# Second mixers' loop: where scores, transposes and values stand among the products of the gates

## The chip, the cores and the metric

The kernel runs on one core of one Trainium2 chip. The metric is the device time of one execution in microseconds, median of three runs. The granted TensorE clock is 1.000 on the mean of the whole execution, the upper one of its two levels (2.4 GHz).

## The reference, cut to what matters

Two blocks run one after the other on 256 tokens of width 1024; each has two layers of FFN, mixer, FFN. The change concerns the mixer of the second block (`hybrid_mixer`), which runs twice, once per layer:

```python
o_a = stick_breaking_attention(...)                     # 4 heads
o_b = nsa_attention(...)                                # 8 heads: compressed, selected, window branch
o_c = dsa_attention(...)                                # 4 heads, the 64 keys of the index
g_a, g_b, g_c = jnp.split(jax.nn.sigmoid(h @ w_gate), 3, axis=-1)
merged = g_a * (o_a @ w_br_a) + g_b * (o_b @ w_br_b) + g_c * (o_c @ w_br_c)
return merged @ w_out
```

`h @ w_gate` is 256x1024 by 1024x3072: 24 products for 128 columns each, called gates 0 to 23. They need nothing of the attention, so they are interleaved with it. With 256 tokens the selected branch sees every block, so it is an attention over all causal keys.

## The kernel before, in words

**Two parts of a weight.** All weights come from HBM in float32 as slots of three chunks; a slot's first two chunks are its front, the third its back. ScalarE rounds a part to float32r (`w_hi`, line 105), VectorE subtracts that from the raw one (`w_lo`, `rest`, line 130: "the low of a part"). A product is then hi x hi + hi x lo + lo x hi. A gate (`gate`, `project`) has 8 chunks of the contraction: first 16 matmuls on the high weights (lines 1110 and 1111), then a wait for the low of its part, then 8 matmuls on the low weights (line 1117). `project` takes a callback `between`, which issues work between these two.

**The loop.** It has steps 0 to 20 over 20 jobs, one pair of heads and one half of the queries (i = 0 or 1) for one branch each. At step s TensorE issues, for the jobs:

- S(s), `scores(s)`: the scores of job s (line 1943 where i = 0, line 1948 where i = 1)
- T(s-2), `turn(s-2)`: the transposes of the probabilities of job s-2 (line 1898)
- G(s), `gate(s + 4)`: H(s), the 16 matmuls on the high weights, and L(s), the 8 on the low ones. At step 2 the transposes of the compressed branch (line 1908) stand between H(2) and L(2)
- V, `values` of two jobs, behind the gate of every odd step from 3 on (lines 1923 and 1931)

Steps 18 to 20 differ (`GATE_SPLIT`, `LAST_STEP`): step 18 has the scores of job 19 inside its gate, step 19 has no gate, step 20 has the last transposes inside its gate.

**The other engines, each in its written order.** VectorE at step s: the mask of job s, M(s) (line 226, needs S(s)); the scaling of job s-1's probabilities (line 2495, releases T(s-1)); at even steps from 4 on the copies of the values; a round of the top-64 search (lines 2422 to 2431); last the low of a weight part, if one is due at this step (`BACK_AT`, `FRONT_AT`, line 130). ScalarE at step s: the copy of T(s-2) (line 2137), the exponentials of job s (line 2154, need M(s)), the rounding of a later part (line 105), the copy of gate s (line 2012, needs L(s)).

**Which low is needed where.** The low made in VectorE's step s is needed by L(s+1):

- step 1 (back), 2 (front); 4 (back), 5 (front); 7 (back), 8 (front); 10 (back), 11 (front); 13 (back), 14 (front); 16 (back), 17 (front)
- L(s) for s = 1, 4, 7, ... works on the second chunk of a front and has no wait of its own

SP's queue issues the loads of the raw slots; a load waits only for the low of the part that was in its buffer.

Of the kernel before, what the change touches and what calls it, by code (L numbers as in the profile page):

```python
# [1097 lines left out]
def project(s, w, base, slot0, q, out, xn=None, between=None):  # L1098

    nc, pe = s.nc, s.nc.tensor  # L1100
    slot, c = slot0 + q // 3, q % 3
    hi, lo = w.parts(slot, c)
    if c != 1:
        pe.wait_ge(w.hi_done[c // 2], base + slot + 1)
    for k in range(KD):
        if xn is not None and k % 2 == 0:
            mark, layer = xn
            mark.need(pe, layer, "xn_ready", k // 2 + 1)
        part = hi[:, k * P:(k + 1) * P]
        nc.tensor.matmul(out, part, s.nl[:, k], start=k == 0, stop=False)  # L1110
        nc.tensor.matmul(out, part, s.nh[:, k], start=False, stop=False)  # L1111
    if between is not None:
        between()
    if c != 1:
        pe.wait_ge(w.split[c // 2], base + slot + 3)
    for k in range(KD):
        last = nc.tensor.matmul(out, lo[:, k * P:(k + 1) * P], s.nh[:, k], start=False,  # L1117
                                stop=k == KD - 1)
    w.taken(last, c)
# [415 lines left out]
VALUES_AT = {(job | 1) + 2 if job < len(JOBS) - 2 else len(JOBS): job for job in range(0, len(JOBS), 2)}  # L1535
LAST_STEP = len(JOBS)
# [8 lines left out]
def out_bank(s, job):  # L1545

    return s.pa[job // (len(JOBS) - 2)]

GATE_AT = dict(zip(list(range(18)) + [19, 20], range(4, GATES)))
# [5 lines left out]
GATE_SPLIT = len(JOBS) - 2  # L1555
# [106 lines left out]
def mix2_tensor(s, m, mark, w, base, slot0, n, layer):  # L1662
    nc, pe = s.nc, s.nc.tensor

    def need(name, k):
        mark.need(pe, layer, name, k)

    def gate(g, between=None):

        if g < 2:  # L1670
            need("dm_ready", 3 + g)
        else:
            need("gate_ready", g - 1)
        if g == 0:
            need("ikT_ready", 1)
        project(s, w, base, slot0, P2_GATE[g], s.pj[g % 2][:, 0:T], between=between)
# [213 lines left out]
    def turn(job):  # L1890
        i = JOBS[job][1]
        need("probs_ready", job + 1)
        if job >= 1:
            need("probsT_ready", job)
        for e in range(2):
            for kc in range(i + 1):
                j = e * (i + 1) + kc
                last = nc.tensor.transpose(s.py[2][:, j * P:(j + 1) * P],
                                           m.scs[job % 3][:, j * P:(j + 1) * P], s.ident[:])
        mark.inc(last, "probsT_done")  # L1900
# [11 lines left out]
    def values(job0):  # L1912
        pair = job0 // 2
        if pair == 0:
            need("cs_ready", 1)
            need("pcT_ready", 1)
        else:
            need("o_ready", pair)
        for job in (job0, job0 + 1):
            p, i, br = JOBS[job]  # L1920
            out = out_bank(s, job0)[:, (job % 2 if br == 3 else 0) * P:][:, 0:P]
            if br == 1:
                nc.tensor.matmul(out, m.vbd[:, 2 * p:2 * p + 2].rearrange("p h d -> p (h d)"),
                                 m.pcT[:, i * P:(i + 1) * P], start=True, stop=False)
            need("probsT_ready", job + 1)
            for e in range(2):
                for kc in range(i + 1):
                    v = {1: m.zi[:, kc, ZI_NVS + p // 2 * DH:][:, 0:DH],
                         2: m.zn[:, kc, ZN_NVW + p // 2 * DH:][:, 0:DH],
                         3: m.zn[:, kc, ZN_DV:ZN_DV + DH]}[br]  # L1930
                    last = nc.tensor.matmul(out[e * DH:(e + 1) * DH], v,  # L1931
                                            m.pT[:, job % 2, e * (i + 1) + kc],
                                            start=br == 3 and kc == 0, stop=kc == i and br != 1)
            mark.inc(last, "pv_done")

    def scores(job):
        p, i, br = JOBS[job]
        if job >= 2:
            need("biased", job - 1)
        kv = {1: p // 2, 2: NSA_GROUPS + p // 2, 3: NKV - 1}[br]  # L1940
        qc = p + (NSA_HEADS // 2 if br == 3 else 0)
        if i == 0:
            last = nc.tensor.matmul(s.py[0 if job % 2 == 0 else 3][:, 0:2 * P],
                                    m.qT[:, qc, 0:P], m.kbd[:, kv, :, 0:P])
        else:
            for e in range(2):
                rows = slice(e * DH, (e + 1) * DH)
                last = nc.tensor.matmul(score_bank(s, job, e), m.qT[rows, qc, P:T],
                                        m.kbd[rows, kv, e])
        mark.inc(last, "scores_done")  # L1950
# [3 lines left out]
        turn(len(JOBS) - 1 - TURN_LAG)  # L1954

    inside = {PCT_AT: turn_compressed, GATE_SPLIT: last_scores, LAST_STEP: turn_last}
    for step in range(LAST_STEP + 1):
        if step < len(JOBS) - 1:
            scores(step)
        if step >= TURN_LAG and step != len(JOBS) - 1:  # L1960
            turn(step - TURN_LAG)
        if step == GATE_SPLIT:
            gate(GATE_AT[step + 1], inside[step])
        elif step in GATE_AT and step != GATE_SPLIT + 1:
            gate(GATE_AT[step], inside.get(step))
        if step in VALUES_AT:
            values(VALUES_AT[step])

    for c in range(KD):
# [599 lines left out]
def build(nc, a):  # L2569
    with ExitStack() as ctx:  # L2570
# [142 lines left out]
        @block.tensor  # L2713
        def _(pe):

            pe.sem_inc(w.used[0], 4)
            pe.sem_inc(w.used[1], 2)
            pe.wait_ge(s.ready, 1)
            for layer in range(LAYERS):
                base, n, f = layer * SLOTS1, 3 * layer, 2 * layer  # L2720
                ffn_tensor(s, w, base, 0, n, f)
                mix1_tensor(s, m1, mark1, w, base, FC, n + 1, layer)
                ffn_tensor(s, w, base, FC + MIX1_SLOTS, n + 2, f + 1)
            for layer in range(LAYERS):
                base, n, f = layer * SLOTS2 + SLOTS2_AT, 3 * layer + X2, 2 * (LAYERS + layer)
                ffn_tensor(s, w, base, 0, n, f)
                mix2_tensor(s, m2, mark2, w, base, FC, n + 1, layer)
                ffn_tensor(s, w, base, FC + MIX2_SLOTS, n + 2, f + 1)
# [167 lines left out]
```

## Time and profile before

| | |
|---|---|
| median of 3 runs | 2235.37 us (2235.28 to 2235.64) |
| the profiled execution's own time | 2236.18 us |
| its span, first to last instruction | 2234.3 us |
| TensorE busy | 2228.1 us |
| VectorE busy | 1834.1 us |
| ScalarE busy | 1131.7 us |
| granted TensorE clock | 1.000 |
| the two loops, in the span | 1328.1 to 1415.0 us and 1916.4 to 2003.8 us |

What lies around the span is 1.9 us of the profiled execution. Matmuls overlap in the pipeline, so a timeline gives each a duration of some 0.28 us while the next starts 0.12 us after it: distances are read from start to start. In a timeline the second column is the time from the first start to the last end of the merged instructions; square brackets at the end give the idle time of the engine before the row and what ended it.

### The profile page before, as it was taken

What the parts mean: (1) busy time and instruction counts of PE and PEld (TensorE: products, weight loads), DVE (VectorE), ACT (ScalarE), POOL (GpSimd) and SP (SyncE); (2) the same over time, 40 slices, a digit from 0 to 9 for tenths busy, and PEclk for the clock granted to TensorE, in tenths of its full rate; (3) what the DMA queues carried; (4) which work ended last, traced back from release to release, by engine and by line L of the source; (5) the groups of instructions that cost most, each with busy time, mean ns of one, the idle gap of its engine ahead of it and who ended that gap; (6) DMA issues with size and microseconds to landing.
All of it is one profiled execution on the core that took longest, in us unless ns stands there. A gap on an engine that the chain in (4) does not pass through costs nothing.

```text
span 2234.3 us, 42466 instructions
## 1 busy us (share of the span) xinstructions
PE 2228.1 (100%) x16140; PEld 2052.3 (92%) x16140; DVE 1834.1 (82%) x3023; ACT 1131.7 (51%) x1503; POOL 4.8 (0%) x10
## 2 busy tenths in 40 slices
PE   9999999999999999999999999999999999999999
PEld 8998999999999999999999889999999998999998
DVE  8888568888888668887988878888898887888887
ACT  5445465445445465444434676654354446766443
POOL 0000000000000000000000000000000000000000
PEclk9999999999999999999999999999999999999999
DMA  7555445555555435654556443555556555344663
GB/s 252 194 194 207 160 153 198 197 196 170 198 197 207 170 133 191 214 192 165 200 190 206 170 152 125 178 196 191 188 178 205 189 172 189 123 141 166 221 196 133
DMA packets 76817, 407.63 MB, mean 182 GB/s; under 512 B 9264, under 2 KB 9920, under 8 KB 44336
## 3 DMA queue, kind: packets, MB, share of 16 engines
q1 hardware_dynamic: 75792, 404.93, 53.2%
q8 instruction: 64, 1.05, 0.2%
q10 hardware_dynamic: 720, 0.89, 0.1%
q0 software_dynamic: 208, 0.49, 0.1%
q14 instruction: 33, 0.27, 0.0%
HBM read 405.23 MB, written 1.05 MB: 182 GB/s over the span
## 4 chain that ended last, share of the span: by engine, by line
PE 97%; DVE 2%; issue 0%; ACT 0%; DVEq 0%; ACTq 0%
PE ps_proj L684 13%; PE ps_aux L693 13%; PE ps_y L263 10%; PE ps_y L264 10%; PE ps_y L265 10%; PE ps_proj L688 7%; PE ps_aux L696 7%; PE ps_proj L1110 4%; PE ps_proj L1117 4%; PE ps_proj L1111 4%; PE ps_proj L263 2%; PE ps_proj L264 1%; PE ps_proj L265 1%; PE ps_aux L651 1%; PE ps_proj L651 1%; PE ps_aux L1931 1%
## 5 line engine op out<-in xcount | busy, mean ns | idle before, releaser
L130 DVE TENSOR_TENSOR w_lo_front<-w_raw_front,w_hi_front 128x2048 fp32r<-128x2048 f32 x238 | 544.1, 2286 | 42.5 <-ACT w_hi_front L105 42.2
L105 ACT CAST w_hi_front<-w_raw_front 128x2048 fp32r<-128x2048 f32 x238 | 452.9, 1903 | 178.6 <-PE ps_aux L696 145.0
L263 PE MATMUL ps_y<-hidden_lo,w_hi_back 128*128 128x256 f32 x1344 | 372.5, 277 | 0.1
L265 PE MATMUL ps_y<-hidden_hi,w_hi_back 128*128 128x256 f32 x1344 | 371.5, 276 | 0.0
L264 PE MATMUL ps_y<-hidden_hi,w_lo_back 128*128 128x256 f32 x1344 | 371.5, 276 | 0.0
L105 ACT CAST w_hi_back<-w_raw_back 128x1024 fp32r<-128x1024 f32 x248 | 259.9, 1048 | 146.8 <-PE ps_y L265 120.1
L877 ACT ACTIVATE silu_gate<-silu_gate 128x256 f32<-128x256 f32 x176 | 73.7, 419 | 508.3 <-DVE silu_gate L914 508.2
L684 PE MATMUL ps_proj<-xt_lo_hi,w_hi_front 128*128 128x512 f32 x1280 | 319.8, 392 | 0.0
L693 PE MATMUL ps_aux<-xt_lo_hi,w_hi_front 128*128 128x512 f32 x1280 | 319.6, 392 | 0.0
L130 DVE TENSOR_TENSOR w_lo_back<-w_raw_back,w_hi_back 128x1024 fp32r<-128x1024 f32 x248 | 302.3, 1219 | 4.0 <-ACT w_hi_back L105 3.3
L684 PEld LDWEIGHTS ps_proj<-xt_lo_hi,w_hi_front 128*128 128x128 f32 x1280 | 228.6, 188 | 39.6
L693 PEld LDWEIGHTS ps_aux<-xt_lo_hi,w_hi_front 128*128 128x128 f32 x1280 | 228.5, 188 | 39.5
L263 PEld LDWEIGHTS ps_y<-hidden_lo,w_hi_back 128*128 128x128 f32 x1344 | 252.3, 188 | 0.6 <-issue 0.3
L265 PEld LDWEIGHTS ps_y<-hidden_hi,w_hi_back 128*128 128x128 f32 x1344 | 252.5, 188 | 0.0
L264 PEld LDWEIGHTS ps_y<-hidden_hi,w_lo_back 128*128 128x128 f32 x1344 | 252.5, 188 | 0.0
L908 DVE TENSOR_REDUCE silu_gate<-ps_proj 128x256 f32<-128x512 f32 x176 | 121.5, 690 | 110.1 <-PE ps_proj L688 109.4
L688 PEld LDWEIGHTS ps_proj<-xt_lo_hi,w_lo_front 128*128 128x128 f32 x1280 | 170.1, 188 | 13.7
L696 PEld LDWEIGHTS ps_aux<-xt_lo_hi,w_lo_front 128*128 128x128 f32 x1280 | 169.9, 188 | 13.6
L688 PE MATMUL ps_proj<-xt_lo_hi,w_lo_front 128*128 128x256 f32 x1280 | 172.2, 277 | 0.0
L696 PE MATMUL ps_aux<-xt_lo_hi,w_lo_front 128*128 128x256 f32 x1280 | 171.9, 277 | 0.0
L920 DVE TENSOR_REDUCE hidden<-ps_aux 128x256 f32<-128x512 f32 x176 | 121.4, 690 | 61.2 <-PE ps_aux L696 61.2
L1110 PE MATMUL ps_proj<-xn_lo_hi,w_hi_front 128*128 128x256 f32 x512 | 127.7, 289 | 0.0
(462 smaller groups left out, 3828.3 us busy)
## 6 DMA issues: line engine op xcount, KB each, us to landing
w_raw_front<-in_stream SPq DMA_DIRECT2D x251, 1024.0 KB, 4.9
w_raw_back<-in_stream SPq DMA_DIRECT2D x252, 512.0 KB, 3.7
m_rel_bias<-in_rel_bias SPq DMA_DIRECT2D x2, 2048.0 KB, 8.0
m_params<-in_params SPq DMA_DIRECT2D x2, 656.0 KB, 4.7
w_raw_front<-in_stream SPq DMA_DIRECT2D x4, 256.0 KB, 6.9
w_raw_front<-in_stream SPq DMA_DIRECT2D x2, 512.0 KB, 8.7
x<-in_x ACTq DMA_DIRECT2D x3, 256.0 KB, 6.7
out<-x SPq DMA_DIRECT2D x3, 256.0 KB, 2.2
```

The costliest lines, as they stand in the source:

```text
L105: self.nc.scalar.copy(self.hi[part][:, parity], self.raw[part][:, parity]).then_inc(self.hi_done[part], by)
L130: eng.tensor_tensor(self.lo[part][:, parity], self.raw[part][:, parity], self.hi[part][:, parity].bitcast(F32), ALU.subtract).then_inc(sel ...
L263: nc.tensor.matmul(out, ah, bl, start=start, stop=False)
L264: nc.tensor.matmul(out, al, bh, start=False, stop=False)
L265: return nc.tensor.matmul(out, ah, bh, start=False, stop=stop)
L684: s.nc.tensor.matmul(bank[:], gate[0][:, k * P:(k + 1) * P], s.xlh[:, k].rearrange("p j t -> p (j t)"), start=k == 0, stop=False)
L688: last = s.nc.tensor.matmul(bank[:, 0:T], gate[1][:, k * P:(k + 1) * P], s.xh[:, k], start=False, stop=k == KD - 1)
L693: s.nc.tensor.matmul(bank[:], up[0][:, k * P:(k + 1) * P], s.xlh[:, k].rearrange("p j t -> p (j t)"), start=k == 0, stop=False)
L696: last = s.nc.tensor.matmul(bank[:, 0:T], up[1][:, k * P:(k + 1) * P], s.xh[:, k], start=False, stop=k == KD - 1)
L908: nc.vector.tensor_reduce(s.act[:, p], s.pj[p][:].rearrange("p (j t) -> p t j", j=2), AX.X, ALU.add).then_inc(s.gate_added, 1)
L920: nc.vector.tensor_reduce(s.hid[:, p], s.pa[p][:].rearrange("p (j t) -> p t j", j=2), AX.X, ALU.add).then_inc(s.up_added, 1)
L1110: nc.tensor.matmul(out, part, s.nl[:, k], start=k == 0, stop=False)
```

## The change

The three kinds of attention work are gathered in one function, `attend(step)`. For steps 0 to 17 it is handed to the gate as `between` and so stands between H(s) and L(s); values whose place was behind the gate of step s-1 come first in it. So the order on TensorE changes

- from  S(s) T(s-2) H(s) L(s) [V]  S(s+1) T(s-1) H(s+1) L(s+1)
- to  H(s) S(s) T(s-2) L(s)  H(s+1) [V] S(s+1) T(s-1) L(s+1)

At step 2 the compressed branch's transposes follow S(2) T(0) in the same place. From step 18 on the order is as before. No instruction is added or taken away, and the orders of VectorE, ScalarE, SP and GpSimd stay as they are.

```diff
     inside = {PCT_AT: turn_compressed, GATE_SPLIT: last_scores, LAST_STEP: turn_last}
-    for step in range(LAST_STEP + 1):
+    def attend(step):
+        if step - 1 in VALUES_AT and step <= GATE_SPLIT:
+            values(VALUES_AT[step - 1])
         if step < len(JOBS) - 1:
             scores(step)
         if step >= TURN_LAG and step != len(JOBS) - 1:
             turn(step - TURN_LAG)
+
+    for step in range(LAST_STEP + 1):
+        def within():
+            attend(step)
+            if step in inside:
+                inside[step]()
+
         if step == GATE_SPLIT:
+            attend(step)
             gate(GATE_AT[step + 1], inside[step])
-        elif step in GATE_AT and step != GATE_SPLIT + 1:
-            gate(GATE_AT[step], inside.get(step))
-        if step in VALUES_AT:
+        elif step in GATE_AT and step < GATE_SPLIT:
+            gate(GATE_AT[step], within)
+        else:
+            attend(step)
+            if step in GATE_AT and step != GATE_SPLIT + 1:
+                gate(GATE_AT[step], inside.get(step))
+        if step in VALUES_AT and step >= GATE_SPLIT:
             values(VALUES_AT[step])
```

## Rows read from the trace of the kernel before

**Rows 1.** The page, part 1: busy time of each engine.

```profile
PE 2228.1 (100%) x16140; PEld 2052.3 (92%) x16140; DVE 1834.1 (82%) x3023; ACT 1131.7 (51%) x1503; POOL 4.8 (0%) x10
```

**Rows 2.** Busy time by stretch: the first loop. us, then busy us and instructions.

```profile
core 0: us, PE busy (x) PEld busy (x) DVE busy (x) ACT busy (x) POOL busy (x), PEclk, DMA share, GB/s
1328.10:1415.00 86.90, 86.90 (x741) 78.57 (x740) 74.90 (x241) 55.56 (x138) 0.00 (x0) 1.00 0.36 120
```

**Rows 3.** Timeline, TensorE, first loop: S(1), L(3), S(4), H(5)'s first two, L(5).

```profile
1331.42 0.59 PE L1943 MATMUL ps_y<-m_k_block,m_qT 128*128 128x256 f32 x2
...
1341.65 1.19 PE L1117 MATMUL ps_proj<-xn_lo_hi,w_lo_front 128*128 128x256 f32 x8
...
1343.58 0.70 PE L1943 MATMUL ps_y<-m_k_block,m_qT 128*128 128x256 f32 x2
...
1348.17 0.36 PE L1110 MATMUL ps_proj<-xn_lo_hi,w_hi_back 128*128 128x256 f32 x1
1348.38 0.28 PE L1111 MATMUL ps_proj<-xn_lo_hi,w_hi_back 128*128 128x256 f32 x1
...
1350.14 1.11 PE L1117 MATMUL ps_proj<-xn_lo_hi,w_lo_back 128*128 128x256 f32 x8
```

**Rows 4.** The same: S(8), L(9), S(10), L(11), L(12).

```profile
1360.84 0.70 PE L1943 MATMUL ps_y<-m_k_block,m_qT 128*128 128x256 f32 x2
...
1367.40 1.21 PE L1117 MATMUL ps_proj<-xn_lo_hi,w_lo_front 128*128 128x256 f32 x8
...
1369.84 0.70 PE L1948 MATMUL ps_y<-m_k_block,m_qT 64*128 64x256 f32 x4
...
1376.41 1.07 PE L1117 MATMUL ps_proj<-xn_lo_hi,w_lo_back 128*128 128x256 f32 x8
...
1381.08 1.10 PE L1117 MATMUL ps_proj<-xn_lo_hi,w_lo_front 128*128 128x256 f32 x8
```

**Rows 5.** The same: S(14), L(15), L(17).

```profile
1387.11 0.70 PE L1948 MATMUL ps_y<-m_k_block,m_qT 64*128 64x256 f32 x4
...
1393.67 1.07 PE L1117 MATMUL ps_proj<-xn_lo_hi,w_lo_front 128*128 128x256 f32 x8
...
1402.34 1.07 PE L1117 MATMUL ps_proj<-xn_lo_hi,w_lo_back 128*128 128x256 f32 x8
```

**Rows 6.** Timeline, TensorE, second loop: L(3).

```profile
1930.37 1.20 PE L1117 MATMUL ps_proj<-xn_lo_hi,w_lo_front 128*128 128x256 f32 x8 [0.29 <-DVE w_lo_front L130]
```

**Rows 7.** Timeline, VectorE, first loop: M(1), low of step 2; M(4), low of step 4.

```profile
1333.29 0.34 DVE L226 CUSTOM_DVE_ANT_0 m_scores<-ps_y,m_causal,m_stats 128x128 f32<-128x128 f32 x1
...
1339.31 2.29 DVE L130 TENSOR_TENSOR w_lo_front<-w_raw_front,w_hi_front 128x2048 fp32r<-128x2048 f32 x1
...
1344.42 0.35 DVE L226 CUSTOM_DVE_ANT_0 m_scores<-ps_y,m_causal,m_stats 128x128 f32<-128x128 f32 x1 [0.46 <-DVE m_weights L2427]
...
1347.17 1.23 DVE L130 TENSOR_TENSOR w_lo_back<-w_raw_back,w_hi_back 128x1024 fp32r<-128x1024 f32 x1
```

**Rows 8.** The same: M(8), low of step 8.

```profile
1361.58 0.35 DVE L226 CUSTOM_DVE_ANT_0 m_z_sbv_cmp<-ps_y,m_causal,m_stats 128x128 f32<-128x128 f32 x1 [0.71 <-PE ps_y L1943]
...
1365.06 2.29 DVE L130 TENSOR_TENSOR w_lo_front<-w_raw_front,w_hi_front 128x2048 fp32r<-128x2048 f32 x1
```

**Rows 9.** The same: M(10), the lows of steps 10 and 11.

```profile
1371.39 0.48 DVE L226 CUSTOM_DVE_ANT_0 m_scores<-ps_y,m_causal,m_stats 128x256 f32<-128x256 f32 x1
...
1374.53 1.23 DVE L130 TENSOR_TENSOR w_lo_back<-w_raw_back,w_hi_back 128x1024 fp32r<-128x1024 f32 x1
...
1378.42 2.29 DVE L130 TENSOR_TENSOR w_lo_front<-w_raw_front,w_hi_front 128x2048 fp32r<-128x2048 f32 x1
```

**Rows 10.** The same: M(14), the lows of steps 14 and 16.

```profile
1387.86 0.48 DVE L226 CUSTOM_DVE_ANT_0 m_z_sbv_cmp<-ps_y,m_causal,m_stats 128x256 f32<-128x256 f32 x1 [0.65 <-PE ps_y L1948]
...
1391.01 2.29 DVE L130 TENSOR_TENSOR w_lo_front<-w_raw_front,w_hi_front 128x2048 fp32r<-128x2048 f32 x1
...
1398.67 1.22 DVE L130 TENSOR_TENSOR w_lo_back<-w_raw_back,w_hi_back 128x1024 fp32r<-128x1024 f32 x1
```

**Rows 11.** Waits, first loop: total us, times, longest us.

```profile
ACT turned_store L2137 <- PE ps_y L1898: 14.8, 16, 2.0
```

## The prediction

> **What bounds the kernel now.** I read the page's busy times first: TensorE is busy for 2228.1 of 2234.3 us [rows 1]. That alone says little, since overlapped matmuls count as busy, so I looked at the loop by stretches: 86.90 us, TensorE busy in all of it, VectorE 74.90 us (86%), ScalarE 55.56 us (64%), clock 1.00 [rows 2]. The second loop, 1916.4 to 2003.8, shows the same within 0.5 us. Then the list of waits: in both loops together TensorE has one wait with a name, 0.29 us at L(3) of the second loop, for the low weights of VectorE [rows 6]. So TensorE sets the time, and what it does is the same after the change: the number of instructions does not change. It can only win what it loses now between instructions, or lose by new waits. What must be read is how early each operand is ready before TensorE asks for it, and whether the new order takes that away.
>
> **What moves.** Up to L(s), the old and the new order have issued the same work: S(s) T(s-2) H(s) against H(s) S(s) T(s-2), and the same values. So without a wait every L(s) starts when it did. But every S(s), T(s-2) and V is later by one H. Its price: in H(5) the second matmul starts 0.21 us after the first, the remaining 15 distances up to L(5) make 1.76 us, or 0.117 each [rows 3]; the first has 0.09 extra for the switch from attention work, which stays with the attention work. Sixteen times 0.117 make **1.88 us**.
>
> VectorE works in order and begins a step with M(s), which needs S(s); the low that L(s+1) waits for comes last in that step. At step 8 it shows how strictly: VectorE sat idle for 0.71 us until S(8) was there, with the low of step 8 behind it [rows 8]. So the time from S(s) to L(s+1) is cut by 1.88 us, VectorE's work between them is not. The number that decides is by how much each low is early now: the end of its row against the start of L(s+1).
>
> - step 2: ends 1341.60, L(3) at 1341.65: 0.05 us [rows 3, 7]
> - step 4: 1348.40 against L(5) at 1350.14: 1.74 [rows 3, 7]
> - step 8: 1367.35 against L(9) at 1367.40: 0.05 [rows 4, 8]
> - step 10: 1375.76 against 1376.41: 0.65; step 11: 1380.71 against 1381.08: 0.37 [rows 4, 9]
> - step 14: 1393.30 against 1393.67: 0.37 [rows 5, 10]
> - step 1: its M is hardly moved (below), and what its low adds to L(2) lies inside the stall at L(3). Steps 5, 7, 13, 16 and 17 have more than 1.88; step 16 has the least of them, 1399.89 against 1402.34: 2.45 [rows 5, 10]. They cost nothing.
>
> **The sum, forward in time.** P is how late TensorE is by then. New S(s) = old S(s) + 1.88 + P. From S(s) to M(s), where VectorE waits for it: 1360.84 to 1361.58, 0.74 us [rows 4, 8]; at step 14, 0.75 [rows 5, 10]. From M(s) to the end of the low I take the old distance, since VectorE is gapless there but for 0.1 to 0.2 us. L starts 0.05 after its low ends. A late L also keeps the 0.09 us of the switch behind its start, where an early one has it ahead of it; I add 0.08 each, except at L(9).
>
> Step 1: new S(1) is 1331.42 + 1.88, M(1) at 1334.04 instead of 1333.29, because VectorE was behind then anyway: only 0.75 late. From M(1) to the end of step 2's low is 8.31 us: 1342.35, so L(3) at 1342.40 instead of 1341.65. P = 0.75 + 0.08, about **0.85** [rows 3, 7].
>
> Step 4: M(4) at 1343.58 + 1.88 + 0.85 + 0.74 = 1347.05; its low takes 3.98: 1351.03. L(5) was to start at 1350.14 + 0.85 = 1350.99, and starts at 1351.08. P about **1.0** [rows 3, 7].
>
> Step 8: M(8) at 1360.84 + 1.88 + 1.0 + 0.74 = 1364.46; to the end of the low 5.77: 1370.23. L(9) due at 1368.40, starts at 1370.28: a stall of 1.88. P = **2.9** [rows 4, 8].
>
> Step 10: M(10) at 1369.84 + 1.88 + 2.9 + 0.75 = 1375.37; 4.37 more: 1379.74, L(11) due at 1379.31, starts 1379.79: P about 3.45. Step 11's low ends 9.34 after M(10), at 1384.71; L(12) due at 1384.53: P about **3.75** [rows 4, 9].
>
> Step 14: M(14) at 1387.11 + 1.88 + 3.75 + 0.75 = 1393.49; 5.44 more: 1398.93. L(15) due at 1397.42, starts 1398.98: P = 5.3, with the switch **5.4** [rows 5, 10].
>
> From step 18 on S and T stand where they stood, all later by P, and M(18) gets the 1.88 us back: VectorE has caught up there. Behind the loop nothing has a clock of its own: the loads wait for lows, which shift along, and the merge waits for TensorE and VectorE. So the 5.4 us go through to the end.
>
> The second loop has the same sum, but it already lost 0.4 us at L(3) [rows 6], which is in the new sum: 5.0 us. Together **10.4 us**.
>
> **What I cost at nothing.** The two kinds of switch stay as many: step 0 gets one more (H(0) stands alone between the compressed scores and S(0)), step 2 one fewer; 0.1 us each, both signs. ScalarE: its copy of gate s must be done before H(s+2). The later exponentials and a 1.9 us rounding lie ahead of it, but ScalarE spends 14.8 us per loop in 16 waits for the transposes alone [rows 11], and each stall of L(s+1) gives it the same time. If that cover were gone at the four steps with a front rounding that are late, I would bound it by 1 us each, 8 us in all. The scaling of job s-2 happens in VectorE's step s-1, ahead of the low; T(s-2) moves as S(s-1) does, so its distance stays. V keeps its distance from T. Loads: delayed by as much as the lows.
>
> A switch's worth could be another than I took. By LDWEIGHTS the loop is busy for 78.57 of 86.90 us [rows 2]: 8.3 us lie open at some 40 switches, about 0.2 each. The Trainium skill (Trainium Kernel Development and Optimization, Best Practices) says to judge the distance from the roofline by MFU and LDWEIGHTS busy share and not by matmul busy time; by that there would be 8.3 us per loop to win, and a change of order is where one might win some. The trace shows the gap at entering and leaving attention work, and the new order enters and leaves it as often, so the sum has nothing for it.
>
> **The rivals.**
>
> - **Paid once.** A shift of a chain by 1.88 us could cost that much once: TensorE waits, and then all is late alike. That gives at most 2 x 1.88 - 0.4 = 3.4 us, 2238.8. Against it: the new S(s) is behind the new L(s-1), so it shifts with P, and the cut distance from S(s) to L(s+1) is cut at every step anew. It would be right if VectorE's waits ahead of its masks (0.46 to 0.71 us at steps 4, 8 and 14 [rows 7, 8, 10]) vanished in favour of the lows, which its order excludes.
> - **Faster.** If it is cheaper to enter attention work behind H than behind L, by the 0.1 us of a switch, 17 steps in two loops give 3.4 us, and the 0.4 us at L(3) come on top: 2231.6. It decides only if the lows are in time, so if VectorE makes up 1.83 us at steps 2 and 8. At 86% busy it hasn't got that.
> - **More than the sum.** A wait costs more than its length (a restart, or ScalarE's bound of 8 us above): seven stalls in each loop with 0.3 us each give 4 us, 2250; with ScalarE's bound 2254. For it speaks that the rows show only one real stall, so its aftermath is hardly priced: the eight matmuls of L(3) and L(9) take 1.19 and 1.21 us, those of L(5) and L(12) 1.11 and 1.10 [rows 3, 4]. Stalls under 2 us leave the clock at 1.00, I assume; the trace has no case of it within a loop.
>
> **How the numbers follow.** The sum is made in the profiled execution, 2236.18 us of its own time (0.8 above the median): it would take 2246.6, and the median 2235.37 + 10.4 = **2245.8 us**. I give the sum 0.75, with a range of its own from 2242 to 2249 (each of the five stalls by 0.3 us either way, in both loops). Paid once: 0.10. More than the sum: 0.10. Faster or no effect: 0.05. What can be told from no change is 0.2%, 4.5 us. Slower needs more than 2239.8: 0.86; within it 0.11 (paid once, no effect); faster by more than 0.2% 0.03. The range that holds 8 in 10 leaves out half of the two tails: 2240.5 to 2250.5.
>
> **What the profile after will show.** If right: in the waits, TensorE at line 1117 for VectorE's `w_lo` (line 130), about 5 us in each loop, the longest near 1.9 us at L(9) and 1.5 at L(15), with L(3), L(11) and L(12) under 1 us; VectorE's waits for scores at M(4), M(8), M(10), M(14) grow; the loop lasts 92 us instead of 87; H(s) never waits. The claim on ScalarE is wrong if line 1110 waits for line 2012. "Paid once" is right if L(3) and L(9) wait and L(11) to L(15) do not. The prediction fails if the lows of VectorE come from elsewhere in time, so if the waits for scores ahead of the masks are not longer than now.

## The result and the profile after

The changed kernel takes 2246.50 us (median of five runs, 2244.43 to 2246.93), the kernel before 2235.28 us in the same job (2234.83 to 2235.64): 11.2 us more, ratio 1.0049, 95% interval 1.0038 to 1.0060. The profiled execution took 2246.93 us with a span of 2245.1 us, 10.8 us longer than before's span. Of all the executions below one of the kernel before and one of the kernel with nine gates ran at a mean clock of 0.60 and 0.65 and took 3413.7 and 3156.5 us; the ratios and intervals leave them out, and the medians would move by less than 0.1 us without them.

The page's part 1 of the changed kernel answers to [rows 1]:

```profile
PE 2230.3 (99%) x16140; PEld 2051.6 (91%) x16140; DVE 1833.3 (82%) x3023; ACT 1129.3 (50%) x1503; POOL 4.8 (0%) x10
```

The counts are the same and no engine does more by over 2.2 us. The time is idle time, so the list of waits comes next, for TensorE over the whole span (engine, what it was about to do, for whom it waited; us in total, how many, the longest):

```profile
PE ps_proj L1117 <- DVE w_lo_front L130: 7.3, 6, 1.7
...
PE ps_proj L1117 <- DVE w_lo_back L130: 0.7, 2, 0.4
```

These are 8.0 us in eight waits, four in each loop, where before had a single one of 0.29 us [rows 6]. Line 1117 is L(s), line 130 a low. No row names line 1110: H(s) never waits. Where the waits stand is seen in the timeline of TensorE, first loop (S(1), L(3), L(5), L(9), L(11), L(12), L(15), then the values behind H(16), L(17); the brackets are the idle time ahead):

```profile
1332.86 0.59 PE L1943 MATMUL ps_y<-m_k_block,m_qT 128*128 128x256 f32 x2
...
1341.86 1.19 PE L1117 MATMUL ps_proj<-xn_lo_hi,w_lo_front 128*128 128x256 f32 x8 [0.56 <-DVE w_lo_front L130]
...
1350.47 1.19 PE L1117 MATMUL ps_proj<-xn_lo_hi,w_lo_back 128*128 128x256 f32 x8
...
1369.64 1.21 PE L1117 MATMUL ps_proj<-xn_lo_hi,w_lo_front 128*128 128x256 f32 x8 [1.74 <-DVE w_lo_front L130]
...
1379.23 1.19 PE L1117 MATMUL ps_proj<-xn_lo_hi,w_lo_back 128*128 128x256 f32 x8 [0.38 <-DVE w_lo_back L130]
...
1384.19 1.19 PE L1117 MATMUL ps_proj<-xn_lo_hi,w_lo_front 128*128 128x256 f32 x8
...
1398.27 1.19 PE L1117 MATMUL ps_proj<-xn_lo_hi,w_lo_front 128*128 128x256 f32 x8 [1.35 <-DVE w_lo_front L130]
...
1401.11 0.38 PE L1923 MATMUL ps_aux<-m_sb_kT,hidden 128*128 128x128 f32 x2
...
1406.95 1.19 PE L1117 MATMUL ps_proj<-xn_lo_hi,w_lo_back 128*128 128x256 f32 x8
```

S(1) was to start at 1331.42 + 1.88 = 1333.30 and starts at 1332.86, so this execution comes to the loop 0.44 us early (the compressed scores ahead of the loop, line 1883, start at 1325.92 against 1326.33: 0.41 of it is there before the change begins). P, how late TensorE is through the change, is therefore the difference of two starts plus 0.44: L(9) at 1369.64 against 1367.40 [rows 4] makes 2.24 + 0.44 = 2.68. The same for the others is in the table further down. L(17) is as late as L(15): behind step 15 nothing is added. The brackets sum to 4.03 us and P to 5.05, since an idle time is counted from the modelled end of the matmul ahead: L(9)'s bracket is 1.74, the delay of its start against L(5)'s is 2.68 - 0.77 = 1.91 us, and L(5) and L(12) are delayed with no bracket at all.

VectorE's timeline shows the other half (M(4), M(8), M(10), M(14), the low of step 14), against [rows 7 to 10]:

```profile
1346.45 0.35 DVE L226 CUSTOM_DVE_ANT_0 m_scores<-ps_y,m_causal,m_stats 128x128 f32<-128x128 f32 x1 [2.28 <-issue]
...
1363.81 0.35 DVE L226 CUSTOM_DVE_ANT_0 m_z_sbv_cmp<-ps_y,m_causal,m_stats 128x128 f32<-128x128 f32 x1 [0.72 <-PE ps_y L1943]
...
1374.81 0.48 DVE L226 CUSTOM_DVE_ANT_0 m_scores<-ps_y,m_causal,m_stats 128x256 f32<-128x256 f32 x1 [1.22 <-issue]
...
1392.78 0.48 DVE L226 CUSTOM_DVE_ANT_0 m_z_sbv_cmp<-ps_y,m_causal,m_stats 128x256 f32<-128x256 f32 x1 [1.43 <-PE ps_y L1948]
...
1395.92 2.29 DVE L130 TENSOR_TENSOR w_lo_front<-w_raw_front,w_hi_front 128x2048 fp32r<-128x2048 f32 x1
```

VectorE's idle time ahead of the masks grew from 0.46, 0 and 0.65 us to 2.28, 1.22 and 1.43 us at steps 4, 10 and 14. Where the trace says "issue" it names no releaser. And the chain of work that ended last, at L(9), holds the mechanism from end to end (start, us, engine, what; pieces of less than 0.1 us are left out):

```profile
1363.14 0.64 PE ps_y L1943 x2
1363.81 0.35 DVE m_z_sbv_cmp L226
1364.17 0.26 DVE m_z_sbv_cmp L226
1364.56 0.73 DVE m_scores L2509 x2
1365.29 0.21 DVE m_attn_hi L2522
1365.56 0.44 issue
1366.00 0.31 DVE m_top L2439
1366.44 0.36 DVE m_weights L2441 x2
1366.83 0.24 DVE m_weights L2444
1367.30 2.30 DVE w_lo_front L130
1369.64 1.21 PE ps_proj L1117 x8
```

It goes from S(8) through VectorE's whole step 8 into the low and back to TensorE at L(9). H(8), which stands ahead of S(8) now, is what S(8) had to let pass.

The second loop is not quite the same. Its timeline (L(15), the first two matmuls of H(16), the values behind it):

```profile
1991.58 1.69 PE L1117 MATMUL ps_proj<-xn_lo_hi,w_lo_front 128*128 128x256 f32 x8 [1.66 <-DVE w_lo_front L130]
1993.07 0.41 PE L1110 MATMUL ps_proj<-xn_lo_hi,w_hi_front 128*128 128x256 f32 x1
1993.29 0.41 PE L1111 MATMUL ps_proj<-xn_lo_hi,w_hi_front 128*128 128x256 f32 x1
...
1996.05 0.38 PE L1923 MATMUL ps_aux<-m_sb_kT,hidden 128*128 128x128 f32 x2
```

The matmuls of H(16) start 0.21 or 0.22 us apart, only the last ones 0.12 again, and L(15) with H(16) takes 1996.05 - 1991.58 = 4.47 us, against 1401.11 - 1398.27 = 2.84 in the first loop. The stretches of that place show why (columns as in [rows 2]):

```profile
core 0: us, PE busy (x) PEld busy (x) DVE busy (x) ACT busy (x) POOL busy (x), PEclk, DMA share, GB/s
1985.00:1990.00 5.00, 4.92 (x38) 3.86 (x36) 3.68 (x13) 3.53 (x7) 0.00 (x0) 1.00 0.40 110
1990.00:1993.00 3.00, 1.42 (x8) 1.42 (x9) 2.96 (x8) 1.00 (x4) 0.00 (x0) 0.85 0.18 27
1993.00:1996.00 3.00, 3.00 (x18) 3.00 (x17) 1.73 (x6) 1.67 (x4) 0.00 (x0) 0.58 0.83 322
1996.00:2000.00 4.00, 4.00 (x37) 3.61 (x37) 2.14 (x10) 1.62 (x6) 0.00 (x0) 1.00 0.00 0
```

In the stretch with the stall of L(15) TensorE was busy for 1.42 of 3.00 us, and the granted clock went from 1.00 to a mean of 0.58 in the next 3 us: mostly the lower level, 1.2 GHz. It cost 4.47 - 2.84 = 1.6 us. Of the five executions of the changed kernel four show a mean clock of 0.999 (2246.26 to 2246.93 us) and one 1.000 (2244.43 us). The one is 2.1 us below the median; the rows show 1.6 of that, and the rest is no more than the 0.8 us by which before's five executions differ.

### The profile page after: what moved, and what is told of

Same layout as the page of the kernel before. It is cut to its first block, busy times and chain, and to the rows that moved or that the text cites. A ratio compares the mean times of both kernels' runs of the same rounds, so it can differ in the third digit from the quotient of the medians.

```text
span 2245.1 us, 42466 instructions
## 1 busy us (share of the span) xinstructions
PE 2230.3 (99%) x16140; PEld 2051.6 (91%) x16140; DVE 1833.3 (82%) x3023; ACT 1129.3 (50%) x1503; POOL 4.8 (0%) x10
## 4 chain that ended last, share of the span: by engine, by line
PE 96%; DVE 3%; issue 1%; DMA 0%; ACT 0%; DVEq 0%; SPq 0%; ACTq 0%
PE ps_proj L684 13%; PE ps_aux L693 13%; PE ps_y L263 10%; PE ps_y L264 10%; PE ps_y L265 10%; PE ps_proj L688 7%; PE ps_aux L696 7%; PE ps_proj L1110 4%; PE ps_proj L1117 4%; PE ps_proj L1111 3%; PE ps_proj L263 2%; PE ps_proj L265 1%; PE ps_proj L264 1%; PE ps_aux L651 1%; DVE w_lo_front L130 1%; PE ps_proj L651 1%
```

## The experiments

The theory is the prediction's: S(s) comes one H later, VectorE works in order, its low comes late by 1.88 us less what it was early, L(s+1) waits, and each such wait is added to the next. The rivals are that the place itself costs (entering attention work behind H and leaving it before L), that a late low is paid once, and that a cost is proportional to how many gates are changed. Each kernel was executed 11 times, the one with steps 8 and 14 together 6 times, and the kernel before 14 to 33 times beside them. Unless said otherwise the edits are made in the changed kernel.

### Nine gates with early lows

Only those steps have the new order whose S(s) has no tight low behind it: six in which VectorE makes no low at all (0, 3, 6, 9, 12, 15) and three whose low is early by more than 1.88 us (5, 16, 17).

```diff
-        elif step in GATE_AT and step < GATE_SPLIT:
+        elif step in GATE_AT and step < GATE_SPLIT and step in (0, 3, 5, 6, 9, 12, 15, 16, 17):
             gate(GATE_AT[step], within)
```

> The attention work stands between H and L only at nine of the eighteen steps: 0, 3, 5, 6, 9, 12, 15, 16 and 17, those whose low is due late or that have none, and which do not push VectorE's next tight step; at the others the old order. Late-low theory: nothing is late, 2235 to 2236 us. Rival, the place itself: half of the loss, 2241. Rival, paid once (one shift of the chain by 1.88 us per loop): 2239.

Measured: 2235.49 us against 2235.31, ratio 1.0001 (0.9991 to 1.0010). TensorE's waits for lows, over the whole span:

```profile
PE ps_proj L1117 <- DVE w_lo_front L130: 0.3, 1, 0.3
```

That is the one wait which before had too. Half of the 18 gates moved and nothing was lost: the place by itself costs nothing that can be told from the 2 us of the interval, where half of the loss would be 5.6 us, and the cost does not go by the number of gates.

### Two gates with tight lows, together and alone

```diff
-        elif step in GATE_AT and step < GATE_SPLIT:
+        elif step in GATE_AT and step < GATE_SPLIT and step in (8, 14):
             gate(GATE_AT[step], within)
```

Steps 8 and 14 together:

> The attention work stands between H and L at two steps only, 8 and 14, the ones with a front low due 0.05 and 0.37 us after its end. Late-low theory: L(9) waits 1.9 us, L(15) 1.6 us, in both loops: 3.5 us per loop, 2242.3 us, and up to 2 us more if TensorE's clock falls after such a wait, as it did once in the changed kernel. Rival, the place itself: 2 of 18 steps, 1.2 us, 2236.5. Rival, paid once: 1.9 us per loop, 2239.

Step 8 alone (`step in (8,)`):

> Attention work between H and L at step 8 alone. Late-low theory: L(9) waits 1.9 us in each loop and nothing else does, because a wait of TensorE moves all later work of both engines alike: 3.9 us for both loops, 2239.2 us in the executions whose clock stays at 1.00; together with the step-14 kernel it gives the loss of tight_8_14 (7.2 us). If TensorE's clock falls after the wait, up to 2.3 us more in such executions. Rival, stalls feed on each other (VectorE, once late, stays late through the sort rounds): the two single steps together cost clearly less than 7.2 us.

Step 14 alone (`step in (14,)`):

> Attention work between H and L at step 14 alone. Late-low theory: L(15) waits 1.88 - 0.37 = 1.5 us in each loop, 3.1 to 3.3 us for both, 2238.5 us; sum with tight_8 7.2 us. Rival as there: clearly less than 7.2 us for the two together.

Measured: together 2242.56 us against 2235.31, ratio 1.0033 (1.0021 to 1.0046); step 8 alone 2238.53 against 2235.09, 1.0015 (1.0006 to 1.0024); step 14 alone 2238.62, 1.0016 (1.0007 to 1.0025). The rows of TensorE with both steps changed, L(9) and L(15) of the first loop:

```profile
1369.46 1.22 PE L1117 MATMUL ps_proj<-xn_lo_hi,w_lo_front 128*128 128x256 f32 x8 [1.73 <-DVE w_lo_front L130]
...
1398.81 1.19 PE L1117 MATMUL ps_proj<-xn_lo_hi,w_lo_front 128*128 128x256 f32 x8 [1.34 <-DVE w_lo_front L130]
```

Two of 18 gates cost 7.25 us, two thirds of the whole. Alone they cost 3.44 and 3.53 us, sum 6.97; together, in the four executions with a clock of 1.000 (2242.12 to 2242.74, median 2242.30), 6.99. So each tight step pays for itself, and one does not shield the next: "paid once" is out.

The two expectations had 3.9 and 3.1 to 3.3 us, the larger price for step 8, since they took the earliness of the first loop for both loops. In the kernel before the second loop has it the other way round (the low of step 8 and L(9), the low of step 14 and L(15)):

```profile
1953.52 2.29 DVE L130 TENSOR_TENSOR w_lo_front<-w_raw_front,w_hi_front 128x2048 fp32r<-128x2048 f32 x1
...
1956.13 1.11 PE L1117 MATMUL ps_proj<-xn_lo_hi,w_lo_front 128*128 128x256 f32 x8
...
1979.94 2.29 DVE L130 TENSOR_TENSOR w_lo_front<-w_raw_front,w_hi_front 128x2048 fp32r<-128x2048 f32 x1
...
1982.29 1.19 PE L1117 MATMUL ps_proj<-xn_lo_hi,w_lo_front 128*128 128x256 f32 x8
```

Step 8's low is 0.32 us early there and step 14's 0.06, against 0.05 and 0.37 in the first loop. With these, step 8 should cost 3.76 - 0.05 - 0.32 = 3.4 us in both loops (3.44 measured) and step 14 3.76 - 0.37 - 0.06 = 3.3 us (3.53 measured).

The other two of the six executions with both steps, 2244.47 and 2244.92 us, have a clock of 0.999. The profiled one shows where it fell, by stretch:

```profile
1360.00:1380.00 20.00, 18.27 (x145) 15.95 (x144) 15.35 (x50) 9.20 (x25) 0.00 (x0) 0.91 0.26 81
```

Here it is the stretch of L(9) in the first loop, 0.91 in the mean of 20 us. From L(9) to L(10) it takes 6.78 us, against 5.23 in the kernel with step 8 alone: 1.55 us, as much as behind L(15) of the changed kernel. The two executions lie 2.4 us above the four in the mean; what goes beyond 1.55 us was not found in the rows and is no more than the 1.5 us by which before's own executions in this comparison differ (2234.62 to 2236.08). Step 8 or step 14 alone had 1.000 in all 22 executions.

### Half of H ahead of the attention work

The attention work is issued behind 8 of the 16 matmuls of H(s), so S(s) is later by 0.94 us instead of 1.88. `gate` hands `half` on to `project`.

```diff
-def project(s, w, base, slot0, q, out, xn=None, between=None):
+def project(s, w, base, slot0, q, out, xn=None, between=None, half=None):
...
+        if k == KD // 2 and half is not None:
+            half()
         part = hi[:, k * P:(k + 1) * P]
...
         elif step in GATE_AT and step < GATE_SPLIT:
-            gate(GATE_AT[step], within)
+            gate(GATE_AT[step], half=within)
```

> The attention work stands in the middle of H, behind 8 of its 16 matmuls, so S(s) is late by 0.94 us instead of 1.88. Late-low theory, by the same sum: only L(9) (0.9 us) and L(15) (0.6 us) wait, L(3), L(5), L(11) and L(12) are in time; 3 us for both loops, 2238.5 us. Rival, a loss in proportion to the shift: 5.5 us, 2240.8. Rival, the place itself (attention work inside a gate): 2246. Rival, paid once: 1.9 us, 2237.2.

Measured: 2238.21 us against 2235.31, ratio 1.0012 (1.0003 to 1.0021), clock 1.000 in all 11. The waits, and L(15) of the first loop (line 1117 is 1119 here):

```profile
PE ps_proj L1119 <- DVE w_lo_front L130: 2.8, 5, 0.8
```

```profile
1394.81 1.21 PE L1119 MATMUL ps_proj<-xn_lo_hi,w_lo_front 128*128 128x256 f32 x8 [0.40 <-DVE w_lo_front L130]
```

Half the shift costs 2.9 us, much less than half of 11.2, and still less than half of the 9.2 that the changed kernel costs at full clock. That is what early lows do: they take a fixed amount from every shift. The prediction's sum with 0.94 gives 0.9 us at L(9) and 0.6 more at L(15), and nothing at L(12): M(10) starts 1.55 us after S(10) in the kernel before and needs 0.75 [rows 4, 9], so VectorE is behind there in any case and S(10) may come 0.8 us later at no cost. The rows of the first loop agree. This execution comes to the loop 0.15 us early by line 1883, so P is 0.73 at L(9), 0.69 at L(12) and 1394.81 - 1393.67 + 0.15 = 1.29 at L(15). The expectation's 3 us was right.

### Lows ahead of the masks

The chain is cut at VectorE: a step's low no longer stands behind its mask.

```diff
     for step_at in range(LAST_STEP + 3):
+        if step_at < GATE_SPLIT and step_at in BACK_AT:
+            w.rest(nc.vector, 1, base + slot0 + BACK_AT[step_at], BACK_AT[step_at] % 2)
+        if step_at < GATE_SPLIT and step_at in FRONT_AT:
+            w.rest(nc.vector, 0, base + slot0 + FRONT_AT[step_at], FRONT_AT[step_at] % 2)
         if step_at < len(JOBS):
...
-        if step_at in BACK_AT:
+        if step_at >= GATE_SPLIT and step_at in BACK_AT:
...
-        if step_at in FRONT_AT:
+        if step_at >= GATE_SPLIT and step_at in FRONT_AT:
```

> The changed kernel, with one move on VectorE: in steps below 18 the low of a weight part is made ahead of the mask M(s) instead of at the end of the step, so it no longer stands behind scores that come late. Late-low theory (the 11 us are L(s+1) waiting for a low that is queued behind M(s)): the waits of TensorE at line 1117 shrink from 8 us to under 1 us, the clock stays at 1.00, and the time is back at 2235 to 2237 us. Rival, the place itself (some 0.3 us per step for attention work between H and L, whatever VectorE does): stays at 2246. Rival, scaling too late (masks and scalings now come up to 2.3 us later, T waits at line 1898 instead): 2240 to 2245 with waits of line 1898 for VectorE.

Measured: 2236.67 us against 2235.31, ratio 1.0006 (0.9997 to 1.0015). TensorE keeps the changed order in all 18 steps, and 9.8 of the 11.2 us are gone. No wait at line 1117 is left; in its place stands one for ScalarE, in the waits and at H(4):

```profile
PE ps_proj L1110 <- ACT squares L2026: 1.7, 2, 1.1
```

```profile
1342.98 0.39 PE L1110 MATMUL ps_proj<-xn_lo_hi,w_hi_front 128*128 128x256 f32 x1 [0.69 <-ACT squares L2026]
```

H(4) needs the copy of the gate of step 2, and that copy is late here. The rows of M(2) and of the copy show by how much, first in this kernel, then in the changed one:

```profile
1338.86 0.48 DVE L226 CUSTOM_DVE_ANT_0 m_z_sbv_cmp<-ps_y,m_causal,m_stats 128x256 f32<-128x256 f32 x1
...
1342.57 0.36 ACT L2026 COPY squares<-ps_proj 128x256 f32<-128x256 f32 x1
```

```profile
1337.17 0.48 DVE L226 CUSTOM_DVE_ANT_0 m_z_sbv_cmp<-ps_y,m_causal,m_stats 128x256 f32<-128x256 f32 x1
...
1340.90 0.35 ACT L2026 COPY squares<-ps_proj 128x256 f32<-128x256 f32 x1
```

M(2) now stands behind a low of 2.3 us and comes some 1.6 us later, and with it ScalarE's exponentials, its rounding and the copy. It is not that a stall at L(3) had covered the wait: in the changed kernel the copy ends at 1341.25 and H(4) starts at 1342.89, 1.6 us later, which is more than the 0.65 us by which L(3) was late. So this wait, read in the first loop, belongs to the new order of VectorE; the second loop's, 1.1 us, was not followed further. 1.7 us of waits stand against 1.4 us of time left.

The same edit of VectorE's order in the kernel before asks whether that order is better in any case:

> The kernel before, with the lows ahead of the masks on VectorE. Late-low theory: the one wait that the kernel before has for a low (0.3 us at L(3) of the second loop) vanishes, at most 0.5 us are won: 2234.8 to 2235.3. If the later masks delay ScalarE's gate copies at steps 1 and 2, as in lows_first_new, 0.7 us per loop come on top: 2236.

Measured: 2237.28 us against 2235.09, ratio 1.0010 (1.0001 to 1.0019), a loss of 2.2 us. The waits, and T(1) of the first loop:

```profile
PE ps_y L1898 <- DVE m_scores L2499: 2.9, 4, 0.9
```

```profile
1340.57 0.44 PE L1898 MATMUL ps_y<-identity,m_scores 128*128 128x128 f32 x2 [0.90 <-DVE m_scores L2499]
```

The low of 2.3 us now makes the scaling late, which the transposes need. The expectation had at most 0.5 us won, or 2236 if ScalarE's copies came late: both were wrong, and the scaling was not in it.

### Lows ahead of the masks, from step 4 on

Both findings together: steps 0 to 3, where the ScalarE wait arises, keep the order of before, the other fourteen have the new order of TensorE and the lows ahead.

```diff
-        elif step in GATE_AT and step < GATE_SPLIT:
+        elif step in GATE_AT and 4 <= step < GATE_SPLIT:
             gate(GATE_AT[step], within)
...
+        if 4 <= step_at < GATE_SPLIT and step_at in BACK_AT:
+            w.rest(nc.vector, 1, base + slot0 + BACK_AT[step_at], BACK_AT[step_at] % 2)
+        if 4 <= step_at < GATE_SPLIT and step_at in FRONT_AT:
+            w.rest(nc.vector, 0, base + slot0 + FRONT_AT[step_at], FRONT_AT[step_at] % 2)
...
-        if step_at in BACK_AT:
+        if not 4 <= step_at < GATE_SPLIT and step_at in BACK_AT:
...
-        if step_at in FRONT_AT:
+        if not 4 <= step_at < GATE_SPLIT and step_at in FRONT_AT:
```

> Steps 0 to 3 as in the kernel before; from step 4 on the new order on TensorE together with the lows ahead of the masks on VectorE. Late-low theory: the 1.3 us that lows_first_new kept over the kernel before are its two waits of H(4) for ScalarE's copy of gate 2, which come from the first steps alone; so this one is back at the kernel before, 2235.0 to 2235.6, with fourteen steps in the new order. Rival, the new order has a price of its own that the waits do not show: 2236.5 as lows_first_new.

Measured: 2235.75 us against 2235.77, ratio 1.0000 (0.9991 to 1.0009), and no wait but the 0.3 us that before has. The order of the change then costs nothing and gives nothing that could be told from the 2 us of the interval. No version here beats the kernel before.

### Scores ahead of H, values and transposes inside

This takes away the shift of S(s) and keeps V and T between H and L. TensorE enters and leaves attention work twice instead of once in each of the steps 2 to 17; at steps 0 and 1 there is nothing to transpose yet, so nothing stands between H and L.

```diff
-        if step < len(JOBS) - 1:
+        if step < len(JOBS) - 1 and step >= GATE_SPLIT:
             scores(step)
...
         elif step in GATE_AT and step < GATE_SPLIT:
+            scores(step)
             gate(GATE_AT[step], within)
```

> The scores S(s) stay ahead of H(s), where they were; only values and transposes stand between H and L. VectorE gets its scores as before. Late-low theory: no wait of TensorE for a low beyond the 0.3 us of before; what remains is the price of the switches, two more per step, 0.1 to 0.2 us each for 36 steps: 7 to 10 us, 2242 to 2246, all of it in longer distances at entering and leaving, none in waits. Rival, it is the late transposes and values (their copies on ScalarE, and the gate copies behind them) that cost: waits of TensorE at lines 1110, 1898 or 1931, clock falling, 2246 or more.

Measured: 2236.81 us against 2235.09, ratio 1.0007 (0.9998 to 1.0016): 1.7 us for 2 x 16 steps with two switches more each, 64, or 0.027 each; the interval reaches from nothing to 3.6 us, 0.06 each. Waits of TensorE for lows make up 0.5 us, of which before has 0.3. The expectation had 0.1 to 0.2 us for one switch and was wrong. Weight loads grouped by line and shape, first loop (busy us, mean ns of one, idle time ahead and what ended it), with scores ahead of H:

```profile
L1898 PEld LDWEIGHTS ps_y<-identity,m_scores 128*128 128x128 f32 x40 | 4.5, 140 | 1.0 <-issue 0.9
...
L1110 PEld LDWEIGHTS ps_proj<-xn_lo_hi,w_hi_front 128*128 128x128 f32 x112 | 21.0, 188 | 1.8 <-issue 1.7
```

and the kernel before:

```profile
L1898 PEld LDWEIGHTS ps_y<-identity,m_scores 128*128 128x128 f32 x40 | 4.6, 140 | 3.0 <-issue 2.5
...
L1110 PEld LDWEIGHTS ps_proj<-xn_lo_hi,w_hi_front 128*128 128x128 f32 x112 | 21.0, 188 | 0.1
```

In these groups the idle time of the weight loads moved: 1.7 us more ahead of H, 2.0 us less ahead of the transposes. (H on back weights has 1.4 us more, too.) That it hangs on whether transposes stand behind scores or behind H is a reading of these two rows and was not tested by itself. The prediction's estimate of 0.2 us a switch shared the open 8.3 us among 40 switches; 64 more of them cost 1.7 us, so the open time does not lie in the entering and leaving, or not only there. The Trainium skill (Trainium Kernel Development and Optimization, Best Practices) judges the distance from the roofline by MFU and the busy share of LDWEIGHTS. The trace agrees in so far as the share of the first loop fell with the loss, from 78.57 of 86.90 us (90%) to 78.25 of 92.10 (85%). But no kernel here won any of the 8.3 us, so none shows that it can be had.

## Why the prediction was right, and where it was off

The predicted time was 2245.8 us, the measured one is 2246.50: slower, inside the range, by the mechanism that the prediction named. Its steps one by one (the measured P of the first loop as worked out above; before's starts are in [rows 3 to 5]):

| | P predicted | P measured |
|---|---|---|
| L(3) | 0.75 at its start | 1341.86 - 1341.65 + 0.44 = 0.65 |
| L(5) | 0.94 | 1350.47 - 1350.14 + 0.44 = 0.77 |
| L(9) | 2.88 | 2.68 |
| L(11) | 3.38 | 1379.23 - 1376.41 + 0.44 = 3.26 |
| L(12) | 3.68 | 1384.19 - 1381.08 + 0.44 = 3.55 |
| L(15) | 5.31 | 1398.27 - 1393.67 + 0.44 = 5.04 |
| L(17) | 5.4 | 1406.95 - 1402.34 + 0.44 = 5.05 |

- **The forward sum** held at every step within 0.35 us. The stall up to L(9), 2.68 - 0.77 = 1.91 us, was predicted as 1.88. At its end P is 5.05 by L(17) and 5.2 by the loop's length (86.81 against 83.51 us from S(1) to the first matmul behind the loop, and 1.88), not 5.4. What is missing lies in pieces of at most 0.14 us, the largest at L(15). One is the 0.08 us for a switch behind a late L: from L(15) to L(17) P grows by 0.01. That small term was mis-sized. (The prediction speaks of five stalls in one place and of seven in another; its own sum has six.)
- **The second loop** was forecast at 5.0 us. From S(1) to the first matmul behind the loop it takes 88.39 us, 4.45 more than before's 83.94, and with the 1.88 by which S(1) itself moved in it makes 6.3. Of that 1.6 are the slower clock at L(15) and H(16), so 4.7 are the sum's. "The same sum" was right in total and not place by place: with the earliness of steps 8 and 14 the other way round, the brackets are 1.46 us at L(9) and 1.66 at L(15), against 1.74 and 1.35 in the first loop.
- **The sum of 10.4 us** was too large at full clock: by the two loops' own rows it is 5.2 + 4.7 = 9.9, and the one execution with a clock of 1.000 is 9.2 above before's median. **The clock** was assumed to stay at 1.00; in four of five executions it did not, for 1.6 us in the rows and 2.1 between the executions. The two errors nearly cancel, so the hit to 0.7 us is better than the reasoning was. "More than the sum" had the right idea, that a stall has an aftermath, and the wrong place for it.
- **The waits** stand where foretold: 4.0 us in each loop in the mean (about 5 was said), the longest in the first loop 1.74 at L(9) and 1.35 at L(15), L(3) and L(11) under 1. L(12) is late by 0.3 us more than L(11), but its row shows no wait of its own.
- **VectorE's waits** grew at M(4), M(10) and M(14), and did not at M(8): 0.72 us against 0.71 [rows 8]. The mask is later there by as much as S(8), but VectorE itself was already late from M(4) on. The reading "its idle time grows" was too simple; its start is what moves.
- **H(s) never waits**: right, and so was costing ScalarE at nothing. The cover that the prediction named for it was not needed at the place looked at: the copy for H(4) is done 1.6 us ahead, and L(3) was late by only 0.65. With the lows ahead of the masks line 1110 waits for 1.7 us in all, but through the late masks, so no run here tests ScalarE at the tight steps without the stalls and with VectorE's order unchanged.
- **The switches** costed at nothing net: shown as far as an interval of 0.1% (2 us) either way goes, by nine gates that moved for 0.2 us.
- **Faster**: with fourteen gates in the new order and no late low the time is equal (1.0000). At the rival's 0.1 us a gate these would have won 2.8 us, which lies outside the interval; a win of less than 2 us is not ruled out. **Paid once**: ruled out by 3.44 + 3.53 us alone against 6.99 together.
- **The loop lasts 92 us**: from 1327.6 to 1419.7, 92.1 us (before 86.9 [rows 2]):

```profile
1327.60:1419.70 92.10, 87.98 (x742) 78.25 (x741) 74.94 (x242) 54.53 (x138) 0.00 (x0) 1.00 0.35 113
```

TensorE is busy for 87.98 us of it, so 4.1 us are open, where before had none; VectorE's 74.94 are the same as its 74.90.

## What to carry to other kernels

When an instruction moves back in one engine's order, list how early each operand that depends on it is ready now, and take the shift less that earliness at each: here 2 tight places of 18 made two thirds of the loss and nine roomy ones made none. And read it in every pass of the loop: in the second one the two tightest places had changed theirs. Carry the lateness forward step by step, since the next link is late by what came before plus its own cut. And if the consumer's order changes, look at whether the producer's in-order queue should change with it, but price that as well: the same reordering of VectorE won 9.8 us under the new order and lost 2.2 under the old.

## What the hardware showed that was not expected

- A single stall of 1.7 us within a loop can be followed by the lower clock: 0.58 in the mean of 3 us behind L(15) of the second loop, 0.91 in the mean of 20 us around L(9) in the kernel with steps 8 and 14. It came in 4 of 5 and in 2 of 6 executions. In the rows it cost 1.6 us each time, about as much again as the stall; between executions 2.1 to 2.4 us. With one tight step in each loop (stalls up to 1.73 us) it came in none of 22, with stalls of at most 0.8 us in none of 11. What decides it was not settled: the same stalls of 1.7 us went without it in the other executions.
- Entering and leaving attention work between products cost 0.027 us per switch over 64 switches, at most 0.06 by the interval, and not the 0.1 to 0.2 that the idle weight loads suggested. The weight loads of 40 transposes idle for 2.5 us where these stand directly behind scores, and for 0.9 us where they stand behind H or values.
